# The second layer's 24 modulation pairs, multiplied in the first layer's latent attention instead of the first expert pass's context attention

## The chip, the cores and the metric

One Trainium2 chip, one of its cores. The metric is the device time of one execution in microseconds (us). The kernel before took 2973.94 us, the median of three runs (2970.39 to 2976.0).

## The reference, cut to what matters

A two-layer block over 256 latent and 256 context tokens of width 1024. In each layer the conditioning vectors give six modulation vectors for the latent tokens and six for the context tokens:

```python
mod = (jax.nn.silu(c) @ w_mod[l] + b_mod[l])[:, None, :]      # (1, 6 * 1024), latent
mod_c = jax.nn.silu(c_ctx) @ w_mod[l] + b_mod[l]              # context
sh1, sc1, gt1, sh2, sc2, gt2 = jnp.split(mod, 6, axis=-1)
h = rms_norm(x, g_norm1[l]) * (1.0 + sc1) + sh1
lat = project_heads(h, w_in[l], rope)          # three token mixers share one projection
ya = window_gqa_latent(...); yb = neighborhood_latent(...); yc = diff_attention_latent(...)
x = x + gt1 * merge_branches(lat, ya, yb, yc, ...)
x = x + gt2 * peer_ffn(h2, ...)                # 128 experts' rows for each token
# layer 0 does the same for the context tokens, with context_attention
```

The second layer's `w_mod[1]` is 1024 x 6144 floats, 25 MB. Nothing in it depends on the tokens, so the product can be made anywhere ahead of the second layer's first norm.

## The kernel before, in words

**Stages.** Front (the first layer's modulation and projections), latent attention of layer 0, its merge and output product, then three expert passes (`gather(0)`, latent of layer 0; `gather(1)`, context of layer 0; `gather(2)`, latent of layer 1), with layer 1's attention before the third. An expert pass has 256 picks. For each, GpSimd gathers 128 rows of 2048 floats (1.05 MB) into one of eight slots (L2043); VectorE takes the dot product (L2730), ScalarE the gelu, its weight and a diagonal (L1818, L1820, L1825), TensorE two picks' sums at a time (L1380). Behind the picks the other work is stepped in ticks by generators. `TOKENS_AT` and `PICKS_AT` fix after which pick each tick comes, the same on all engines. In pass 0 this is the whole context path of layer 0: query products, context attention (29 ticks on the 42 picks from 64 to 105), head norm, merge, output product, the queries of pass 1.

**Weights.** All weights come as pairs of 128 x 2048 floats (1.05 MB) through a ring of four buffers. SP issues the loads in one fixed order (`RUNS`); a load waits until the pair four before it is used. Layer 1's 24 modulation pairs stand in that order between the context queries' and the context merge's pairs.

**The moved work.** A group is 512 columns of `w_mod[1]`, two pairs, 12 groups. `second_group` (L1175) multiplies the pairs into PSUM bank 7, 8 matmuls in four column strips of 32 (L675; the trace has two records for each fp32 matmul). ScalarE's `second_row` copies the bank to `mod_row` (L1899). `second_columns` (L1168) turns the row into eight columns of bank 6 with four small matmuls (L1172), and VectorE's `copy_y` copies them to `mod_raw` (L2659). In the kernel before, TensorE does a group after the scores (L1132) of every even tick of the context attention, and the columns ahead of the values (L1165) of every odd one.

**Latent attention of layer 0.** 24 steps: 12 head pairs (units 0 to 3, 4 to 7, 8 to 11 for the three mixers) in two query tiles. TensorE's order in step n is scores of step n + 2 (L958), transposes of n (L970), values of n - 1 (L992). VectorE: maxima of n + 1 (L2279 to L2284), normalising of n (L2294 to L2301), copy of the values of n - 2 (L2308). ScalarE: exponentials of n + 1 (L1664), copy of the transposed probabilities of n (L1676). Units 8 to 11 need half the transposes and values. The values go to columns 0 to 127 of bank 6 in even and bank 7 in odd steps. In this stage SP has the first four merge pairs in the ring and waits for the merge.

Of the kernel before, what the change touches and what calls it, by code (L numbers as in the profile page):

```python
# [165 lines left out]
def _number():  # L166
    at, dram = 0, 0

    def run(count, kind, again=None):
        nonlocal at, dram  # L170
        RUNS.append((at, count, kind, dram if again is None else again))
        at += count
        if again is None:
            dram += count
        return at - count

    first = MOD_PAIRS
    mods = 2 * MOD_FIRST
    run(mods, "mod", again=0)
    QKV_AT.append(at)  # L180
    for j in range(QKV_PAIRS):
        run(1, "dense", again=first + j)
        if j < len(MOD_AFTER):
            run(MOD_AFTER[j], "mod", again=mods)
            mods += MOD_AFTER[j]
    assert mods == MOD_PAIRS
    dram = first + QKV_PAIRS
    merge = dram
    MERGE_AT.append(run(MERGE_PAIRS, "dense"))
    WOUT_AT.append(run(WOUT_PAIRS, "dense"))  # L190
    queries = dram
    WQ_AT.append(run(WQ_PAIRS, "raw"))
    keys0 = dram
    dram += 1
    QKV_AT.append(run(RUN_PAIRS[CTX_Q], "raw", again=first))
    run(MOD_PAIRS, "mod")
    MERGE_AT.append(run(MERGE_PAIRS, "raw", again=merge))
    WOUT_AT.append(run(WOUT_PAIRS, "raw", again=merge + MERGE_PAIRS))
    WQ_AT.append(run(WQ_PAIRS, "raw", again=queries))
    first = dram  # L200
    dram += QKV_PAIRS
    QKV_AT.append(run(RUN_PAIRS[LAT_1], "raw", again=first))
    GATES_AT.append(run(GATE_PAIRS, "raw"))
    QKV_AT.append(run(RUN_PAIRS[LAT_KV], "raw", again=first + FIRST_KEY // 2))
    QKV_AT.append(run(RUN_PAIRS[CTX_1], "raw", again=first + FIRST_KEY // 2))
    MERGE_AT.append(run(BRANCH_PAIRS, "raw"))
    WOUT_AT.append(run(WOUT_PAIRS, "dense"))
    WQ_AT.append(run(WQ_PAIRS, "raw"))
    return at, dram + 1, [keys0, keys0, dram]


TOTAL_PAIRS, DRAM_PAIRS, KEYS_DRAM = _number()
MODS = [p for at, count, kind, _ in RUNS if kind == "mod" for p in range(at, at + count)]
DENSE = [p for at, count, kind, _ in RUNS if kind == "dense" for p in range(at, at + count)]

# [28 lines left out]
def build(nc, x_in, small_in, lambda_in, const_in_dram, rope_in, bias_in, stream_in, experts_in, out):  # L244
# [8 lines left out]
    with ctx:  # L253
# [160 lines left out]
        work = words(F_WORK, 512)  # L414
        hot = words(F_WORK, 512).rearrange("p (h k i) -> p h k i", h=2, k=TOPK)
        mod_rows = words(15872, 4096)
        keys_r = [spare[:, PAIR:2 * PAIR], spare[:, PAIR:2 * PAIR], spare[:, PAIR:2 * PAIR]]
        finals = [at[:, 0:DC * P].rearrange("p (c t) -> p c t", c=DC) for at in (spare, big)]

        arrived = [sem(f"arrived{i}") for i in range(RING)]  # L420
        mod_pair_used = sem("mod_pair_used")
        small_in_sem = sem("small_in_sem")
        const_in_sem = sem("const_in_sem")
        x_in_sem = sem("x_in_sem")
# [191 lines left out]
        @block.sync  # L616
        def _(sp):
            sp.dma_start(small[:, :], small_in).then_inc(small_in_sem, 16)

            sp.dma_start(lambdas_sb, lambda_in).then_inc(lambda_in_sem, 16)  # L620

            def load(p):

                if p >= RING:
                    sp.wait_ge(*used(p - RING))
                sp.dma_start(ring[:, p % RING, :], stream_in[dram_of(p), :, :]).then_inc(arrived[p % RING], 16)

            def load_keys(r):

                if r == 1:  # L630
                    sp.wait_ge(h_ready, 4 * DC)
                else:
                    sp.wait_ge(wout_done, DC * (r + 1))
                sp.dma_start(keys_r[r], stream_in[KEYS_DRAM[r], :, :]).then_inc(keys_in, 16)

            for p in range(TOTAL_PAIRS):
                load(p)
                if p == MERGE_AT[2] + 1:
                    sp.wait_ge(row_used, PICKS)
                    for stored in gate_stored:  # L640
                        sp.wait_ge(stored, 16 * (GATES_1 // STAGED))
                    sp.dma_start(words(DUP, 4096), gate_store[:, 0:4096]).then_inc(gates_back, 16)
                    sp.dma_start(words(ACTS - 256, 2048), gate_store[:, 4096:6144]).then_inc(gates_back, 16)
                if p == WQ_AT[0] + 3:
                    load_keys(0)
                if p == WQ_AT[1] + 3:
                    load_keys(1)
                if p == WQ_AT[2] + 3:
                    load_keys(2)
            for tile in range(2):  # L650
                sp.wait_ge(out_ready, tile + 1)
                sp.dma_start(out[:, :, tile_of(tile)], finals[tile]).then_inc(out_stored[tile], 16)
            for stored in out_stored:
                sp.wait_ge(stored, 16)
# [3 lines left out]
        def _(pe):  # L658
# [285 lines left out]
            def attention(l):  # L944
# [29 lines left out]
                def values(n):  # L974
# [3 lines left out]
                    pe.wait_ge(probt_copied, a + 1)  # L978
                    if a >= 2:
                        pe.wait_ge(y_copied, a - 1)  # L980
                    y = ps[:, 6 + a % 2, 0:P]
                    for m in range(2 if u < 8 else 1):
                        for t in range(nt):
# [9 lines left out]
                                      start=(t == 0), stop=(t == nt - 1))  # L993
                    last.then_inc(y_done, 1)

                pe.wait_ge(proj_copied, PROJ0[RUNS_OF_UNITS] if l else PROJ0[1])
                pe.wait_ge(roped, (l + 1) * len(ROPED))
                pe.wait_ge(v_copied, V0[RUNS_OF_UNITS] if l else V0[1])
# [4 lines left out]
                for n in range(len(steps)):  # L1003
                    if n + 2 < len(steps):
                        scores(n + 2)
                    transposes(n)
                    if n >= 1:
                        values(n - 1)
                values(len(steps) - 1)

            def merge_item(item):
# [109 lines left out]
            def context_attention():  # L1121
# [26 lines left out]
                def values(u):  # L1148
                    a = CTX0 + u
                    pe.wait_ge(probt_copied, a + 1)  # L1150
                    if u >= 1:
                        pe.wait_ge(y_copied, a)
                    second_columns(u)
                    for qt in range(2):
                        y = ps[:, 6, tile_of(qt)]
                        for t in range(2):
# [8 lines left out]
                                last = mm(y[at, :], v, probt_c[:, qt, m, tile_of(t)], start=(t == 0), stop=(t == 1))  # L1165
                    last.then_inc(y_done, 1)

                def second_columns(g):  # L1168
                    pe.wait_ge(mod_row_copied, MOD_GROUPS + g + 1)
                    for u in range(4):  # L1170
                        at = N_LAT + 2 * u
                        last = mm(ps[:, 6, at:at + 2], mod_row[:, g % 2, tile_of(u)], sel, start=True, stop=True)  # L1172
                    last.then_inc(mod_cols_done, 1)

                def second_group(g):  # L1175
                    if g:
                        pe.wait_ge(mod_row_copied, MOD_GROUPS + g)
                    for pair in range(2):
                        mod_pair(MOD_GROUPS + g, pair, 7)

                pe.wait_ge(sides_found, 8)
                pe.wait_ge(proj_copied, PROJ0[CTX_Q + 1])
                for k in range(ATTENTION_TICKS):
                    if k % 2 == 0:
                        if k // 2 in CTX_STEPS:
                            scores(k // 2)
                        if 0 <= k // 2 - 1 < MOD_GROUPS:
                            second_group(k // 2 - 1)
                    else:
                        if (k - 5) // 2 in CTX_STEPS:  # L1190
                            values((k - 5) // 2)
# [289 lines left out]
        def _(act):  # L1481
# [167 lines left out]
            def attention(l):  # L1649
# [18 lines left out]
                def copy_probt(i):  # L1668
# [5 lines left out]
                    if a >= 2:  # L1674
                        act.wait_ge(y_done, a - 1)
                    nc.scalar.activation(probt[:, a % 2, 0:m, 0:nk], ps[:, 4:4 + m, 0:nk], ACT.Copy)\  # L1676
                        .then_inc(probt_copied, 1)

                exps(0)
                for i in range(len(steps)):  # L1680
                    if i + 1 < len(steps):
                        exps(i + 1)
                    copy_probt(i)

            def head_norm(l):
                act.wait_ge(y_copied, STEP0[l] + len(STEPS[l]))
# [183 lines left out]
            def context_attention():  # L1870
# [21 lines left out]
                                         ps[:, 4:6, 0:m * N_CTX].rearrange("p q (m k) -> p q m k", m=m), ACT.Copy)\  # L1892
                        .then_inc(probt_copied, 1)

                def second_row(g):
                    act.wait_ge(mod_group_done, MOD_GROUPS + g + 1)
                    if g >= 2:
                        act.wait_ge(mod_cols_done, len(MOD_PARTS) + g - 1)
                    nc.scalar.activation(mod_row[:, g % 2, :], ps[:, 7, :], ACT.Copy).then_inc(mod_row_copied, 1)  # L1899

                for k in range(ATTENTION_TICKS):
                    if k % 2 == 1:
                        if k // 2 in CTX_STEPS:
                            exps(k // 2)
                        if 0 <= k // 2 - 1 < MOD_GROUPS:
                            second_row(k // 2 - 1)
                    elif k // 2 - 2 in CTX_STEPS:
                        copy_probt(k // 2 - 2)
                    yield
# [158 lines left out]
        def _(dve):  # L2068
# [190 lines left out]
            def attention(l):  # L2259
# [43 lines left out]
                def copy_y(i):  # L2303
                    _, s, u, qt = steps[i]
                    a = STEP0[l] + i
                    dve.wait_ge(y_done, a + 1)
                    t0 = s * N_LAT + qt * P
                    v.tensor_scalar(yt[:, u, t0:t0 + P], ps[:, 6 + a % 2, 0:P], 0.5 if l and u < 8 else 1.0, None, ALU.mult)\  # L2308
                        .then_inc(y_copied, 1)
# [314 lines left out]
            def context_attention():  # L2624
# [31 lines left out]

                def copy_y(u):
                    dve.wait_ge(y_done, CTX0 + u + 1)
                    v.tensor_copy(mod_raw[:, 4 * u:4 * u + 4, :], ps[:, 6, N_LAT:N_LAT + 8].rearrange("p (u s) -> p u s", s=2))\  # L2659
                        .then_inc(mod_cols_copied, 1)  # L2660
                    v.tensor_scalar(yt_c[:, u, :], ps[:, 6, 0:N_LAT], 0.5 if u < 8 else 1.0, None, ALU.mult)\
                        .then_inc(y_copied, 1)

# [324 lines left out]
```

## Time and profile before

| what | value |
|---|---|
| median of three runs (all) | 2973.94 us (2970.39, 2973.94, 2976.0) |
| span of the profiled execution | 2972.4 us |
| its own time | given as that span; the median lies 1.5 us above it |
| mean granted TensorE clock | 0.878 |
| busy share of the span | PE 78%, PEld 45%, DVE 60%, ACT 40%, POOL 29% |
| moved | 1017.59 MB, mean 342 GB/s |
| chain that ended last | PE 48%, DMA 28%, DVE 12%, ACT 6%, POOL 3% |

PE is TensorE's matmuls, PEld its weight loads, DVE VectorE, ACT ScalarE, POOL GpSimd, SP SyncE. A span is from the first to the last instruction. Matmuls are pipelined and their ends are modelled, so busy times of PE overlap; the distance from one instruction's start to the next one's says more. Shares are means over stages with different limits; the rows below are of single stages.

### The profile page before, as it was taken

What the parts mean: (1) busy time and instruction counts of PE and PEld (TensorE: products, weight loads), DVE (VectorE), ACT (ScalarE), POOL (GpSimd) and SP (SyncE); (2) the same over time, 40 slices, a digit from 0 to 9 for tenths busy, and PEclk for the clock granted to TensorE, in tenths of its full rate; (3) what the DMA queues carried; (4) which work ended last, traced back from release to release, by engine and by line L of the source; (5) the groups of instructions that cost most, each with busy time, mean ns of one, the idle gap of its engine ahead of it and who ended that gap; (6) DMA issues with size and microseconds to landing.
All of it is one profiled execution on the core that took longest, in us unless ns stands there. A gap on an engine that the chain in (4) does not pass through costs nothing.

```text
span 2972.4 us, 32849 instructions
## 1 busy us (share of the span) xinstructions
PE 2333.2 (78%) x11156; PEld 1349.1 (45%) x11156; DVE 1794.2 (60%) x4505; ACT 1174.4 (40%) x3338; POOL 868.7 (29%) x794
## 2 busy tenths in 40 slices
PE   5999998877879988956669888877998855555655
PEld 3787897434336644611115555423787511111111
DVE  3328655785665556368876556444665877776554
ACT  4215533334753324334443333333433433433333
POOL 0000001343223334334443333332000444444442
PEclk8999998989979999977779999998999988777777
DMA  7631255999999999999999999996413999999997
GB/s 278 225 129 51 81 175 205 421 360 416 420 421 405 421 421 413 421 361 422 421 420 394 422 417 421 421 421 276 186 61 145 406 422 422 421 415 421 417 422 296
DMA packets 145383, 1017.59 MB, mean 342 GB/s; under 512 B 16064, under 2 KB 21312, under 8 KB 22720
## 3 DMA queue, kind: packets, MB, share of 16 engines
q0 software_dynamic: 112032, 810.08, 66.2%
q1 hardware_dynamic: 29440, 199.59, 17.2%
q10 hardware_dynamic: 3744, 5.83, 0.5%
q8 instruction: 88, 1.44, 0.2%
q14 instruction: 79, 0.65, 0.1%
HBM read 1011.25 MB, written 4.19 MB: 342 GB/s over the span
## 4 chain that ended last, share of the span: by engine, by line
PE 48%; DMA 28%; DVE 12%; ACT 6%; POOL 3%; issue 3%; ACTq 0%; POOLq 0%; SPq 0%; DVEq 0%
DMA att<-experts_in,att 26%; PE ps L1380 14%; DVE att L2730 5%; PE ps L1230 4%; PE ps L663 3%; POOL att L2043 3%; PE ps L665 3%; PE ps L664 3%; DMA ring<-stream_in 2%; PE ps L816 2%; PE ps L992 2%; PE ps L846 2%; PE ps L1292 2%; PE ps L958 1%; PE ps L970 1%
## 5 line engine op out<-in xcount | busy, mean ns | idle before, releaser
L1380 PE MATMUL ps<-att 128*64 128x512 f32 x3072 | 958.4, 757 | 550.4 <-ACT att L1825 550.3
L2043 POOL DMA_INDIRECT att<-experts_in,att x768 | 855.8, 1114 | 1684.6 <-PE ps L1380 1181.2
L2730 DVE CUSTOM_DVE_ANT_0 att<-att 128x1024 f32<-128x1024 f32 x768 | 930.0, 1224 | 577.8 <-DMA att<-experts_in,att 573.2
L1380 PEld LDWEIGHTS ps<-att 128*64 128x64 f32 x3072 | 221.6, 160 | 1154.5 <-ACT att L1825 800.0
L1818 ACT ACTIVATE att<-att 128x1 f32<-128x1 f32 x768 | 154.0, 201 | 923.9 <-DVE att L2730 922.1
L1825 ACT ACTIVATE att<-const,att 128x64 f32<-128x64 f32 x768 | 267.0, 348 | 71.5 <-ACT att L1820 1.1
L1820 ACT ACTIVATE att<-att 128x1 f32<-128x1 f32 x768 | 226.1, 294 | 25.0
L2096 DVE TENSOR_TENSOR ring_lo<-ring,wt_hi 128x2048 fp32r<-128x2048 f32 x41 | 94.0, 2292 | 178.2 <-ACT wt_hi L1494 178.2
L1494 ACT ACTIVATE wt_hi<-ring 128x2048 fp32r<-128x2048 f32 x41 | 78.3, 1910 | 166.2 <-DMA ring<-stream_in 106.0
L663 PE MATMUL ps<-h,wt_hi 128*128 128x256 f32 (+1 forms) x360 | 114.4, 318 | 17.7 <-DVE h L2110 9.0
L664 PE MATMUL ps<-h,wt_hi 128*128 128x256 f32 (+1 forms) x360 | 112.3, 312 | 0.0
L665 PE MATMUL ps<-h,ring_lo 128*128 128x256 f32 (+1 forms) x360 | 112.2, 312 | 0.0
L2031 POOL DMA_DIRECT2D att<-bias_in x16 | 8.9, 556 | 336.2 <-DVE stat L2284 334.5
L846 PE MATMUL ps<-att,ring 128*128 128x256 f32 x384 | 90.1, 389 | 0.0
L1230 PE MATMUL ps<-spare,ring 128*128 128x256 f32 x384 | 88.6, 384 | 0.0
L1292 PE MATMUL ps<-spare,ring 128*128 128x256 f32 x384 | 87.5, 383 | 0.0
L846 PEld LDWEIGHTS ps<-att,ring 128*128 128x128 f32 x384 | 72.3, 193 | 28.6 <-issue 19.4
L663 PEld LDWEIGHTS ps<-h,wt_hi 128*128 128x128 f32 x360 | 71.6, 199 | 27.8 <-DVE ring_lo L2096 14.3
L1230 PEld LDWEIGHTS ps<-spare,ring 128*128 128x128 f32 x384 | 72.2, 191 | 20.7 <-issue 6.5
L1292 PEld LDWEIGHTS ps<-spare,ring 128*128 128x128 f32 x384 | 71.5, 190 | 22.0 <-issue 13.0
L816 PE MATMUL ps<-att,ring 128*128 128x256 f32 x336 | 79.7, 391 | 0.0
L816 PEld LDWEIGHTS ps<-att,ring 128*128 128x128 f32 x336 | 63.5, 194 | 27.7 <-issue 18.7
(293 smaller groups left out, 3407.4 us busy)
## 6 DMA issues: line engine op xcount, KB each, us to landing
ring<-stream_in SPq DMA_DIRECT2D x183, 1024.0 KB, 9.0
att<-experts_in,att POOLq DMA_INDIRECT x768, 12.6
att<-bias_in POOLq DMA_DIRECT2D x16, 256.0 KB, 2.9
spare<-stream_in SPq DMA_DIRECT2D x3, 1024.0 KB, 6.9
gate_store<-att ACTq DMA_DIRECT2D x24, 128.0 KB, 8.1
x<-x_in ACTq DMA_DIRECT2D x1, 2048.0 KB, 8.1
att<-gate_store SPq DMA_DIRECT2D x1, 2048.0 KB, 11.1
att<-gate_store SPq DMA_DIRECT2D x1, 1024.0 KB, 13.2
```

Source lines behind the costliest of these rows:

```text
L663: mm(dst, a[0], b[0], start=start, stop=False)
L664: mm(dst, a[0], b[1], start=False, stop=False)
L665: return mm(dst, a[1], b[0], start=False, stop=stop)
L816: last = mm(ps[:, 2 + i % 2, 0:N_LAT], raw_slot(p0, i * DC + c), h1_plain[:, c, :], start=(c == 0), stop=(c == DC - 1))
L846: last = mm(ps[:, 6 + g % 2, 0:N_LAT], raw_slot(GATES_AT[0], g * DC + c), h1_plain[:, c, :], start=(c == 0), stop=(c == DC - 1))
L1230: last = mm(ps[:, 2 + item % 6, 0:N_CTX], raw_slot(p0, b), src, start=(c == 0), stop=(c == count - 1))
L1292: last = mm(ps[:, pq_bank(r, u), 0:N_LAT], raw_slot(p0, u * DC + c), h2_plain[:, c, :], start=(c == 0), stop=(c == DC - 1))
L1380: last = mm(ps[HALF * s:HALF * (s + 1), d, :], diag[:, (m + s) % DIAGS, :], rows[:, (m + s) % SLOTS, D + 512 * d:D + 512 * (d + 1)], start ...
L1820: nc.scalar.activation(acts[:, n:n + 1], acts[:, n:n + 1], ACT.Copy, scale=gates[:, r % 2, n:n + 1])\
L1825: nc.scalar.activation(diag[:, m % DIAGS, :], fold, ACT.Copy, scale=acts[:, n:n + 1])\
L2043: nc.gpsimd.indirect_dma_start(out=rows[:, m % SLOTS, :], out_offset=None, in_=experts_in, in_offset=bass.IndirectOffsetOnAxis(ap=index[:, ...
L2730: v.tensor_tensor_reduce(out=u_row, in0=u_row, in1=dup[:, n // HK, n % 2, :], scale=1.0, scalar=0.0, op0=ALU.mult, op1=ALU.add, accum_out= ...
```

## The change

The 24 pairs leave the ring's order. They get two buffers of their own, in words that the first layer's attention leaves free, and own semaphores; SP loads two ahead of the merge's first pairs and the others behind the merge's first four, each when the pair two before it is used. A group is multiplied in every even step of the first layer's latent attention, behind the values of the step before, into bank 6. It waits until the values of the step two before are copied out of that bank. ScalarE copies the row behind the transposed probabilities of the same step; the columns go ahead of the values of the even step, and VectorE copies them ahead of these values. In the context attention, group, row, columns and copy go.

```diff
@@ _number
     QKV_AT.append(run(RUN_PAIRS[CTX_Q], "raw", again=first))
-    run(MOD_PAIRS, "mod")
+    second = dram
+    dram += MOD_PAIRS
     MERGE_AT.append(run(MERGE_PAIRS, "raw", again=merge))
@@ build
+        second_pairs = words(C_QY, 2 * PAIR).rearrange("p (b k) -> p b k", b=2)
+        second_in = [sem(f"second_in{i}") for i in range(2)]
+        second_used = sem("second_used")
@@ sync
+            def load_second(q):
+                if q >= 2:
+                    sp.wait_ge(second_used, q - 1)
+                sp.dma_start(second_pairs[:, q % 2, :], stream_in[SECOND_DRAM + q, :, :]).then_inc(second_in[q % 2], 16)
...
             for p in range(TOTAL_PAIRS):
                 load(p)
+                if p == MERGE_AT[0] - 1:
+                    for q in range(2):
+                        load_second(q)
+                if p == MERGE_AT[0] + RING - 1:
+                    for q in range(2, MOD_PAIRS):
+                        load_second(q)
@@ tensor, attention, values(n)
                     pe.wait_ge(probt_copied, a + 1)
                     if a >= 2:
                         pe.wait_ge(y_copied, a - 1)
+                    if l == 0 and n % 2 == 0:
+                        second_columns(n // 2)
...
@@ tensor, attention
+                def second_group(g):
+                    if g:
+                        pe.wait_ge(y_copied, 2 * g - 1)
+                    for pair in range(2):
+                        pe.wait_ge(second_in[pair], 16 * (g + 1))
+                        for k in range(4):
+                            last = mm(ps[32 * k:32 * k + 32, 6, :], cond[:, 4 * pair + k, :],
+                                      second_pairs[:, pair, k * 512:(k + 1) * 512], start=(pair == 0), stop=(pair == 1))
+                        last.then_inc(second_used, 1)
@@ tensor, attention, the loop over steps
                     transposes(n)
                     if n >= 1:
                         values(n - 1)
+                    if l == 0 and n % 2 == 0:
+                        second_group(n // 2)
@@ tensor, context_attention (second_columns moves to attention as it is)
-                    second_columns(u)
...
-                def second_group(g):
-                    if g:
-                        pe.wait_ge(mod_row_copied, MOD_GROUPS + g)
-                    for pair in range(2):
-                        mod_pair(MOD_GROUPS + g, pair, 7)
...
-                        if 0 <= k // 2 - 1 < MOD_GROUPS:
-                            second_group(k // 2 - 1)
@@ scalar, attention (the same leaves context_attention, with bank 7 and mod_group_done)
+                def second_row(g):
+                    act.wait_ge(second_used, 2 * g + 2)
+                    if g >= 2:
+                        act.wait_ge(mod_cols_done, len(MOD_PARTS) + g - 1)
+                    nc.scalar.activation(mod_row[:, g % 2, :], ps[:, 6, :], ACT.Copy).then_inc(mod_row_copied, 1)
...
                     copy_probt(i)
+                    if l == 0 and i % 2 == 0:
+                        second_row(i // 2)
@@ vector, attention, copy_y(i) (the same copy leaves context_attention's copy_y)
+                    if l == 0 and i % 2 == 0:
+                        dve.wait_ge(mod_cols_done, len(MOD_PARTS) + i // 2 + 1)
+                        v.tensor_copy(mod_raw[:, 2 * i:2 * i + 4, :], ps[:, 6, N_LAT:N_LAT + 8].rearrange("p (u s) -> p u s", s=2))\
+                            .then_inc(mod_cols_copied, 1)
```

## Rows read from the trace of the kernel before

**Rows 1.** Stretches: A:B us, their length, then busy us (instructions), clock, DMA share, GB/s
```profile
core 0: us, PE busy (x) PEld busy (x) DVE busy (x) ACT busy (x) POOL busy (x), PEclk, DMA share, GB/s
250.00:306.00 56.00, 56.00 (x500) 44.94 (x499) 50.56 (x125) 39.00 (x85) 3.29 (x6) 1.00 0.10 30
705.00:872.00 167.00, 128.32 (x790) 61.11 (x786) 103.36 (x263) 106.90 (x278) 42.70 (x42) 0.85 1.01 418
```

**Rows 2.** Chain of waits, latent attention, units 0 to 7: start us, us, what
```profile
261.96 1.07 PE ps L958 x8
263.03 1.02 PE ps L970 x8
264.05 1.51 PE ps L992 x16
265.56 1.07 PE ps L958 x8
...
301.63 1.07 PE ps L958 x8
```

**Rows 3.** TensorE in order of time, latent attention, units 8 to 11: start, us [idle before]
```profile
304.73 1.14 PE L958 MATMUL ps<-att 64*128 64x256 f32 x8
305.81 0.66 PE L970 MATMUL ps<-const,att 128*128 128x128 f32 x4
306.30 1.06 PE L992 MATMUL ps<-att 128*128 128x128 f32 x8
307.29 1.14 PE L958 MATMUL ps<-att 64*128 64x256 f32 x8
308.85 0.66 PE L970 MATMUL ps<-const,att 128*128 128x128 f32 x4 [0.43 <-DVE att L2301]
...
311.82 0.66 PE L970 MATMUL ps<-const,att 128*128 128x128 f32 x4 [0.35 <-DVE att L2301]
...
314.80 0.66 PE L970 MATMUL ps<-const,att 128*128 128x128 f32 x4 [0.35 <-DVE att L2301]
```

**Rows 4.** TensorE in order of time, context attention, a moved group in its place
```profile
766.49 1.94 PE L1380 MATMUL ps<-att 128*64 128x512 f32 x8 [1.91 <-ACT att L1825]
768.36 1.14 PE L1132 MATMUL ps<-att 64*128 64x256 f32 x8
769.42 1.92 PE L675 MATMUL ps<-ring,cond 128*32 128x512 f32 x16
771.28 1.05 PE L1172 MATMUL ps<-const,mod_row 128*128 128x2 f32 x8
772.26 1.09 PE L1165 MATMUL ps<-spare,att 128*64 128x128 f32 x16
```

**Rows 5.** Chain of waits, context attention, its moved instructions and two longest transfers
```profile
740.45 0.49 ACT mod_row L1899
...
748.54 1.85 PE ps L675 x16
752.27 0.98 PE ps L1172 x8
...
787.47 24.64 DMA att<-experts_in,att
...
831.90 2.04 PE ps L675 x16
...
847.06 1.80 PE ps L1172 x8
856.60 18.29 DMA att<-experts_in,att
```

**Rows 6.** VectorE's waits, 705 to 872 us: us in total, times, longest
```profile
DVE att L2632 <- PE ps L1132: 26.3, 8, 5.7
DVE mod_raw L2659 <- PE ps L1165: 17.7, 7, 5.0
DVE att L2730 <- DMA att<-experts_in,att: 14.9, 6, 3.7
```

**Rows 7.** TensorE in order of time, context attention, behind a longer wait
```profile
826.21 3.68 PE L1380 MATMUL ps<-att 128*64 128x512 f32 x8 [2.68 <-ACT att L1825]
829.82 2.08 PE L1132 MATMUL ps<-att 64*128 64x256 f32 x8
```

**Rows 8.** The ring's loads (L626), all 183 of them
```profile
DMA to landing us min/median/max: 4.7/9.0/18.0
```

More of the change, by code:

```diff
@@ L208, in _number @@
     WQ_AT.append(run(WQ_PAIRS, "raw"))
-    return at, dram + 1, [keys0, keys0, dram]
-TOTAL_PAIRS, DRAM_PAIRS, KEYS_DRAM = _number()
+    return at, dram + 1, [keys0, keys0, dram], second
+TOTAL_PAIRS, DRAM_PAIRS, KEYS_DRAM, SECOND_DRAM = _number()
 MODS = [p for at, count, kind, _ in RUNS if kind == "mod" for p in range(at, at + count)]
@@ L994, in values, with second_columns @@
                     last.then_inc(y_done, 1)
+                def second_group(g):
[7 more added lines that the diff above has]
+                        last.then_inc(second_used, 1)
+                def second_columns(g):
+                    pe.wait_ge(mod_row_copied, MOD_GROUPS + g + 1)
+                    for u in range(4):
+                        at = N_LAT + 2 * u
+                        last = mm(ps[:, 6, at:at + 2], mod_row[:, g % 2, tile_of(u)], sel, start=True, stop=True)
+                    last.then_inc(mod_cols_done, 1)
                 pe.wait_ge(proj_copied, PROJ0[RUNS_OF_UNITS] if l else PROJ0[1])
@@ L1166, in values @@
                     last.then_inc(y_done, 1)
[L1168 to L1173, printed above, removed]
-                def second_group(g):
-                    if g:
-                        pe.wait_ge(mod_row_copied, MOD_GROUPS + g)
-                    for pair in range(2):
-                        mod_pair(MOD_GROUPS + g, pair, 7)
                 pe.wait_ge(sides_found, 8)
@@ L1893, in copy_probt @@
                         .then_inc(probt_copied, 1)
[L1895 to L1899, printed above, removed]
                 for k in range(ATTENTION_TICKS):
@@ L1904, in context_attention @@
                             exps(k // 2)
-                        if 0 <= k // 2 - 1 < MOD_GROUPS:
-                            second_row(k // 2 - 1)
                     elif k // 2 - 2 in CTX_STEPS:
@@ L2658, in copy_y @@
                     dve.wait_ge(y_done, CTX0 + u + 1)
-                    v.tensor_copy(mod_raw[:, 4 * u:4 * u + 4, :], ps[:, 6, N_LAT:N_LAT + 8].rearrange("p (u s) -> p u s", s=2))\
-                        .then_inc(mod_cols_copied, 1)
                     v.tensor_scalar(yt_c[:, u, :], ps[:, 6, 0:N_LAT], 0.5 if u < 8 else 1.0, None, ALU.mult)\
```

## The prediction, as it was put on record before the changed kernel ran

> **What bounds the kernel now.** I looked first at the clock and at the busy time of each engine by stretch. In the first layer's latent attention (the 24 steps between about 244 and 325 us) TensorE is busy all the time at the full granted clock of 1.00, while the DMA engines work a tenth of the time. In the first expert pass's context attention (picks 64 to 105, about 705 to 872 us) it is the other way round: the DMA engines are full at 418 GB/s, and TensorE, VectorE and ScalarE are busy 128, 103 and 107 of 167 us [rows 1]. So the change carries work from where only the DMA is short to where only the DMA is free, and the question is what paces each stage. The chain of waits tells that. In the latent attention's steps 5 to 16 the chain is TensorE alone: scores 1.07, transposes 1.02, values 1.51, then the next step's scores; 11 steps from 261.96 to 301.63 us, 3.61 us each [rows 2]. From step 17 on (units 8 to 11, half the transposes and values) VectorE sets the pace: TensorE's transposes wait 0.35 to 0.43 us for VectorE in each step, and a step takes 2.98 us [rows 3]. In the context attention the chain runs through all engines in turn; most of it is neither a transfer nor a moved instruction. VectorE lost 14.9 us there to expert rows that had not landed, but 26.3 and 17.7 us to scores and values from TensorE [rows 6].
>
> **What is removed and added.** The 24 pairs are the same matmuls on both sides. Per group of two pairs, the 8 matmuls (16 records) hold TensorE 1.86 us, from 769.42 to the next instruction at 771.28; the four column matmuls hold it 0.98 us, from 771.28 to 772.26 [rows 4]. That is 2.84 us a group, 34 us in 12 groups. ScalarE's row copy and VectorE's copy of eight columns move with them.
>
> **Cost in the latent attention.** A group goes into every even step behind the values of the step before, its columns ahead of the values of the next. Steps 0 to 15 (units 0 to 7; rows 2 show most of them) are paced by TensorE, so 8 groups cost their full 8 x 2.84 = 22.7 us. In steps 16 to 23 TensorE's own sum without waits is scores 1.08 (304.73 to 305.81), transposes 0.49, values 0.99: 2.56 us [rows 3]. Two steps with a group take 2 x 2.56 + 2.84 = 7.96 us, where VectorE's pace was 2 x 2.98 = 5.96: 2.0 us for each of 4 groups, 8 us. Together 31 us. From below: were one group of each kind hidden where the pipeline of steps fills and drains, 31 - 2.84 - 2.0 = 26 us; from above, all 34 us and an estimated 0.3 us at each group for the three new waits (no row shows them), 38 us. I take 31, for the chain rows show no gap.
>
> What lies beside: TensorE waits for the copied value of the step before last and for two loads. Behind it are the next scores, for which VectorE's maxima wait; with 5.0 us a step VectorE has more than a microsecond to spare, so the copy is done in time. ScalarE's row copy waits for the group, and the exponentials of the step after next stand behind it. They come some 3 us later, but VectorE needs them only after the next scores and maxima, which are later by the group too. Both copies I cost at nothing for this reason; if that cover fails the row copies' 0.5 us each [rows 5] would come on the path, 6 us, which the upper end allows for.
>
> **The loads.** Twenty-four of 1 MB are issued by SP. Two go out before the merge weights' first four, long before the attention, in a queue with nothing urgent behind them. The others stand ahead of the fifth merge pair, which waits for the merge anyway. A load landed in 4.7 us at the least, 9.0 us at the median of all [rows 8]. Two of them on an idle DMA take about 4.7 + 2.5 = 7.2 us (1.05 MB at 418 GB/s is 2.5 us), and TensorE comes back after 8 to 10 us. I cost them at nothing.
>
> **Gain in the context attention.** Upper end: if transfers pace it, 24 x 2.5 = 60 us. It can hardly be more, for VectorE's and ScalarE's 103 and 107 busy us, less their copies, leave about 100 us, and so do 42 picks of 1.05 MB at 2.5 us. Lower end: 0, or below if the clock falls (next paragraph). Between them I go by the chain of waits, which names what was late last. Moved instructions are on it ten times: four row copies of 0.49 (2.0), three groups of 1.85, 1.85 and 2.04 (5.7), three column sets of 0.98, 0.98 and 1.80 (3.8): 11.5 us [rows 5]. Two transfers of expert rows are on it with 24.64 and 18.29 us, but that is a latency that begins long before VectorE needs the rows; what VectorE waited for rows is 14.9 us in all [rows 6], and with the rows in time it would wait for scores a little later in some of the six cases. I take 10 us. Against that stands the clock.
>
> After a wait of 2.68 us the next picks' matmuls took 3.68 us and the scores 2.08 [rows 7], after one of 1.91 us they took 1.94 and 1.14 [rows 4]; the first at the low level (1.2 GHz), the second at the high one (2.4). The group that goes away is what filled some of TensorE's waits for ScalarE; such a low stretch costs (3.68 - 1.94) + (2.08 - 1.14) = 2.7 us. I expect two more of them in twelve units: 5.5 us. So the gain is 11.5 + 10 - 5.5 = 16 us, and the other ends are 0 and 60.
>
> The Trainium skill, "TensorE: Matmul & The Clock Gate", section "HAM oscillation — how this bites in real kernels", says that a TensorE that waits between bursts is put back to the lower clock, each burst anew. The two stretches just named agree. It speaks against this change: it takes filler away from a stage with a mean clock of 0.85 and gives it to one that stood at 1.00. By the rule alone nearly every unit would be slow, which is a rival below.
>
> **Sum.** 31 - 16 = +15 us on the profiled execution's span of 2972.4 us, 2987.4; the median of the timed runs lies 1.5 us above that span, so 2989 us, 0.5% slower. Nothing after the two stages changes: the merges behind each have the same loads, and their first four pairs are in the ring before they start, as now.
>
> **Rivals.**
> *The transfers pace the context attention (faster).* For it: the DMA is full over the whole stretch, and the chain has pieces of 24.6 and 18.3 us of expert rows. Against it: VectorE's waits for rows are a third of its waits for TensorE. Its price: each pair taken away saves its 2.5 us, 60 us in all, so 2973.9 + 31 - 60 = 2945 us. The change is faster by over 0.2% as soon as more than 37 us of the 60 come back. The Trainium skill, "Perfetto Trace Analysis", section "Roofline", would have it so: it puts a single core's practical ceiling at its 16 DMA engines' some 435 GB/s, and 418 GB/s is all but there; by that the stretch is bound by bytes, and what else is on its chain doesn't count. Chance 0.20, partial cases included.
> *A wash.* Cost at its lower end, 26 to 28 us, and the chain pieces all come back with VectorE's full 14.9 us and no fall of the clock, 11.5 + 15 = 26: 2974 us. Chance 0.18.
> *The clock eats the gain.* Some eight of twelve units become slow at 2.7 us, 21.6 us, as much as the 21.5 us of chain pieces and row waits: no gain, and 2973.9 + 31 = 3005 us. The same comes out if the two buffers refill too slowly: at 9.0 + 2.5 = 11.5 us a group against 10.1 (two steps of 3.61 and a group of 2.84), 1.5 us in 8 groups and 3.5 in 4, 26 us more, 3015 with the gain kept. Against the second: the DMA is idle there. Chance 0.09 together.
> *That it does not do what it says* would be groups that still wait in the old place; nothing of the kind is in the code.
>
> **How the numbers follow.** The forecast has 0.53: TensorE paces one stage, a chain the other, +6 to +30 us, 2980 to 3004. About 0.2% (6 us) is what a measurement of this kernel can tell from no change. The forecast and the third rival are slower, 0.62; the wash is same, 0.18; the first rival is faster, 0.20. The range goes from cost 26 with a gain of 38 (2962) to cost 38 with no gain (3012), which leaves most of the full transfer case and the slow loads out.
>
> **What would show it.** In the latent attention: transposes of even and odd steps about 10 us a pair apart, then 8, TensorE without idle time, and no wait for a load. From its first scores to its last values about 30 us more. In the context attention: DMA share well below 1, VectorE's waits for rows near nothing, waits for scores still there, a clock below 0.85, and picks 64 to 105 in some 150 us. I am wrong if that stretch comes down to 130 us or less (the transfers paced it), or if the latent attention grows by less than 25 us (TensorE had more room than the chain says).

## The result, and the profile after

| | before | after |
|---|---|---|
| median of the timed runs, 9 of each (lowest to highest) | 2971.5 us (2967.68 to 2977.8) | 2984.13 us (2979.91 to 2989.26) |
| span of the profiled execution | 2972.4 us | 2983.3 us |
| mean granted TensorE clock | 0.878 | 0.876 |

The changed kernel takes 1.0041 of the time of the kernel before, interval [1.0031, 1.0052]: 12.6 us slower, where 15 were forecast. To see where they come from I set the two traces against each other at five points, in us from the start of each span. They are starts of single instructions: transposes (L970 before, L986 after) and VectorE's dot products (L2730 before, L2753 after).

| point | before | after | length, after less before |
|---|---|---|---|
| transposes of step 0 | 244.61 | 242.88 | |
| transposes of step 23 | 322.38 | 348.93 | 77.8 to 106.05, +28.3 |
| dot product of pick 64 | 704.52 | 730.15 | 382.1 to 381.2, -0.9 |
| dot product of pick 106 | 872.43 | 882.83 | 167.9 to 152.7, -15.2 |
| dot product of pick 113 | 893.79 | 902.80 | 21.4 to 20.0, -1.4 |

From pick 113 to the end the difference stays between 8 and 11 us. So two stages make the result, one +28.3, the other -16.6 (to pick 113, when the last ticks' effect is over). Single executions of the kernel before lie 10 us apart here and up to 15 in the experiments below, and pieces in which nothing was changed differ by up to 4 us; what is read from one trace is read with that in mind.

The stretches by engine, with the columns of [rows 1] (the two rows of before stand there), after:

```profile
core 0: us, PE busy (x) PEld busy (x) DVE busy (x) ACT busy (x) POOL busy (x), PEclk, DMA share, GB/s
250.00:317.00 67.00, 67.00 (x601) 48.37 (x601) 45.29 (x119) 36.60 (x79) 3.29 (x6) 1.00 0.63 233
730.00:883.00 153.00, 98.50 (x504) 44.06 (x500) 102.70 (x253) 99.91 (x265) 43.48 (x42) 0.79 0.80 307
```

The latent attention keeps its full clock and TensorE is never idle, while the DMA engines now work there. In the context attention the DMA share is down from 1.01 to 0.80, TensorE's busy time from 128 to 98.5 us, and its clock from 0.85 to 0.79. The chain of waits of the latent attention (start, us, what), which answers to [rows 2]: one even step with a group and the odd one behind it.

```profile
253.70 1.51 PE ps L1010 x16
255.21 1.85 PE ps L1020 x16
257.06 1.07 PE ps L974 x8
258.13 1.02 PE ps L986 x8
259.16 0.79 PE ps L1028 x8
259.95 1.51 PE ps L1010 x16
261.46 1.07 PE ps L974 x8
262.53 1.02 PE ps L986 x8
263.55 1.51 PE ps L1010 x16
265.06 1.85 PE ps L1020 x16
```

It is TensorE alone, as before, with the group (L1020) and the columns (L1028) put in at full length: 255.21 to 265.06, 9.85 us for two steps instead of 7.21. The steps of units 8 to 11, TensorE in order of time, for [rows 3]; an idle time would stand in brackets, and there is none:

```profile
331.52 1.92 PE L1020 MATMUL ps<-att,cond 128*32 128x512 f32 x16
333.38 1.14 PE L974 MATMUL ps<-att 64*128 64x256 f32 x8
334.45 0.66 PE L986 MATMUL ps<-const,att 128*128 128x128 f32 x4
334.94 0.95 PE L1028 MATMUL ps<-const,mod_row 128*128 128x2 f32 x8
335.75 1.14 PE L1010 MATMUL ps<-att 128*128 128x128 f32 x8
336.82 1.14 PE L974 MATMUL ps<-att 64*128 64x256 f32 x8
337.89 0.66 PE L986 MATMUL ps<-const,att 128*128 128x128 f32 x4
338.39 1.06 PE L1010 MATMUL ps<-att 128*128 128x128 f32 x8
339.37 1.92 PE L1020 MATMUL ps<-att,cond 128*32 128x512 f32 x16
```

All waits of TensorE's matmuls from 243 to 352 us (us in total, times, longest): one in the last steps, and one for a row copy. None is for a load; only weight loads into the array waited for one, 2.8 us in 5 cases, and beside the matmuls before them.

```profile
PE ps L986 <- DVE att L2322: 0.6, 1, 0.6
PE ps L1028 <- ACT mod_row L1704: 0.2, 1, 0.2
```

The 24 loads themselves (L644), to compare with [rows 8]:

```profile
DMA to landing us min/median/max: 4.8/6.5/13.2
```

VectorE's waits from 730 to 883 us, with the columns of [rows 6]:

```profile
DVE att L2657 <- PE ps L1169: 32.9, 9, 5.4
DVE att L2684 <- PE ps L1201: 11.2, 5, 6.0
DVE att L2669 <- ACT att L1910: 2.7, 2, 2.1
DVE att L2753 <- DMA att<-experts_in,att: 1.0, 1, 1.0
```

The wait for expert rows is all but gone (14.9 to 1.0 us). The waits for scores and values stay: 44.0 us became 44.1. What they consist of is in the chain of waits, one unit of the context attention after (three dots mark pieces left out):

```profile
797.54 3.68 PE ps L1401 x8
801.23 1.60 PE ps L1169 x8
802.85 1.23 DVE att L2657
...
804.32 1.93 ACT spare L1910 x8
806.26 1.28 ACT L1847
...
808.18 0.35 ACT att L1854
...
809.04 0.36 ACT att L1854
809.44 3.42 PE ps L1401 x8
```

A ring of three engines: two picks' sums, scores, maxima, exponentials, 1.28 us of a table load ahead of the gelu, the diagonals, and the next sums, 11.9 us later. From 733 us to the end of the stretch no transfer stands among the chain's longer pieces any more, nor a moved instruction. TensorE's part of it became slower: before, 8 of the 22 sums (L1380) took more than 2.6 us and the rest mostly 1.94; after it is 12 of 21 (L1401). What they take above 1.94 us each, called their surplus below, is 12.5 us before and 19.8 after. The scores were slow four times in either.

### The profile page after: what moved, and what is told of

Same layout as the page of the kernel before. It is cut to its first block, busy times and chain, and to the rows that moved or that the text cites. A ratio compares the mean times of both kernels' runs of the same rounds, so it can differ in the third digit from the quotient of the medians.

```text
span 2983.3 us, 32861 instructions
## 1 busy us (share of the span) xinstructions
PE 2329.1 (78%) x11156; PEld 1344.2 (45%) x11156; DVE 1795.8 (60%) x4505; ACT 1174.0 (39%) x3338; POOL 861.3 (29%) x794
## 4 chain that ended last, share of the span: by engine, by line
PE 48%; DMA 28%; DVE 12%; ACT 6%; issue 2%; POOL 2%; ACTq 0%; SPq 0%; POOLq 0%; DVEq 0%
DMA att<-experts_in,att 26%; PE ps L1401 14%; DVE att L2753 5%; PE ps L1251 4%; PE ps L679 3%; PE ps L681 3%; PE ps L680 3%; POOL att L2064 2%; DMA ring<-stream_in 2%; PE ps L1010 2%; PE ps L862 2%; PE ps L832 2%; PE ps L1313 2%; PE ps L1300 2%; PE ps L974 2%
## 5 line engine op out<-in xcount | busy, mean ns | idle before, releaser
L1401 PE MATMUL ps<-att 128*64 128x512 f32 x3072 | 965.2, 762 | 568.9 <-ACT att L1854 568.6
L2753 DVE CUSTOM_DVE_ANT_0 att<-att 128x1024 f32<-128x1024 f32 x768 | 930.6, 1224 | 580.4 <-DMA att<-experts_in,att 576.1
L1401 PEld LDWEIGHTS ps<-att 128*64 128x64 f32 x3072 | 222.1, 161 | 1175.3 <-ACT att L1854 823.8
L679 PEld LDWEIGHTS ps<-h,wt_hi 128*128 128x128 f32 x360 | 71.5, 199 | 24.8 <-DVE ring_lo L2117 12.6
## 6 DMA issues: line engine op xcount, KB each, us to landing
att<-experts_in,att POOLq DMA_INDIRECT x768, 12.6
```

The source lines that it names most:

```text
L679: mm(dst, a[0], b[0], start=start, stop=False)
L1401: last = mm(ps[HALF * s:HALF * (s + 1), d, :], diag[:, (m + s) % DIAGS, :], rows[:, (m + s) % SLOTS, D + 512 * d:D + 512 * (d + 1)], start ...
L2753: v.tensor_tensor_reduce(out=u_row, in0=u_row, in1=dup[:, n // HK, n % 2, :], scale=1.0, scalar=0.0, op0=ALU.mult, op1=ALU.add, accum_out= ...
```

## The experiments

Two theories, as the texts below use them. **Chain:** a chain through all engines paces the context attention; the moved instructions stand on it, so their leaving it makes the larger part of the gain, and rows that come in time the rest. **Transfers:** the bytes pace it, so the loads make the whole gain, up to 60 us. A third question is whether the loads cost something in the latent attention. Each kernel below was timed 5 to 12 times; the kernel before, run beside them, had a median of 2972.03 us in the first four experiments and of 2972.18 in the others. "Stretch" is from the dot product of pick 64 to that of pick 106 (before 167.9 us, after 152.7), and "steps" is from the transposes of step 0 to those of step 23 (77.8 and 106.05).

**Leaving the work out in both places.** Not computed: the second layer's modulation.

```diff
-                    if l == 0 and n % 2 == 0:
-                        second_group(n // 2)
...
-                        load_second(q)
```

> The changed kernel with the second layer's modulation left out altogether (no loads, groups, row copies, columns; the second layer's norms then use the first layer's product). It gives cost and gain of the move apart. Theory of the chain (TensorE paces the latent attention, a chain through all engines the context attention): 17 to 20 us below the kernel before, about 2953 us, and the latent attention back at 76 us from the first to the last transposes; so the latent part of the changed kernel costs about 28 us. Theory of the transfers (the bytes pace the context attention): 60 us below, 2912 us.

Measured: 2955.8 us (2952.36 to 2959.72), ratio 0.995 [0.9934, 0.9967]. Steps 77.3, stretch:

```profile
699.00:852.80 153.80, 98.72 (x504) 44.57 (x500) 102.28 (x253) 99.70 (x263) 42.56 (x41) 0.79 0.80 307
```

So all that the pairs cost in their old place is 16.2 us, near the chain theory's 17 to 20 and far from 60, and the changed kernel has taken back just that. What they cost in the new place is 2984.1 - 2955.8 = 28.3 us (28.9 when each is set against the runs of the kernel before made beside it). The two agree with the two stages of the traces, 16.6 and 28.3.

**Old place, work without loads.** The groups stay in the context attention with matmuls, rows and columns, but read `x`, which is resident, instead of the pairs.

```diff
-    run(MOD_PAIRS, "mod")
+    dram += MOD_PAIRS
...
-                        mod_pair(MOD_GROUPS + g, pair, 7)
+                        for k in range(4):
+                            last = mm(ps[32 * k:32 * k + 32, 7, :], cond[:, 4 * pair + k, :],
+                                      x[:, 4 * pair + k, :], start=(pair == 0), stop=(pair == 1))
+                    last.then_inc(mod_group_done, 1)
```

> The kernel before, its 12 groups in their old place in the context attention with all matmuls, rows and columns, but the 24 loads left out: the matmuls read 512 columns of x instead. Chain: rows of experts come in time, about 10 us below the kernel before (2961), and the rest of the gain of e1_none is missing. Transfers: all of what e1_none gains. If only the work counted: as the kernel before.

Measured: 2955.74 us (2952.68 to 2961.39), 0.9947 [0.9931, 0.9963]. The stretch, and VectorE's waits in it:

```profile
696.80:854.20 157.40, 121.77 (x792) 57.90 (x790) 103.34 (x263) 106.59 (x278) 41.73 (x42) 0.90 0.80 305
```

```profile
DVE att L2635 <- PE ps L1132: 25.3, 9, 5.7
DVE mod_raw L2662 <- PE ps L1165: 22.6, 9, 5.0
DVE att L2647 <- ACT att L1884: 2.1, 1, 2.1
DVE att L2733 <- DMA att<-experts_in,att: 2.0, 2, 1.8
```

With all of the work still in place, leaving out its loads gives the 16.3 us that leaving out everything gives: the gain is the bytes. That is the outcome put down for the transfers; the chain theory's 2961 us did not come. No instruction of TensorE waits for a load in this stretch of the kernel before, and the gathers' median time to landing falls from 18.9 to 7.7 us, so the loads cost by making the gathers late. The stretch of this one trace is 10.5 us shorter (11.6 to pick 113), not 16.3, so the work may cost up to some 4 us there; the two medians, 0.06 us apart with intervals of 5 us to either side, neither show that nor exclude it.

**Old place, loads without work.** The pairs come through the ring as before, but each is only touched by one matmul of two columns; row, columns and copies are left out.

```diff
-                        mod_pair(MOD_GROUPS + g, pair, 7)
+                        q = MODS[2 * (MOD_GROUPS + g) + pair]
+                        wait_pair(pe, q)
+                        mm(ps[0:32, 7, 0:2], cond[:, 4 * pair, :], ring[:, q % RING, 0:2], start=True, stop=True)\
+                            .then_inc(*((mod_group_done, 1) if pair else (mod_pair_used, 1)))
```

> The kernel before with the 24 loads in their old place, but hardly any work on them: one matmul of two columns for each pair, no row copies, no columns (the product is left out). Chain: 11.5 us of moved instructions go from the chain and the lower clock takes some 5 back, so 3 to 8 us below the kernel before. Transfers: no change, within 3 us.

Measured: 2970.97 us (2965.36 to 2982.15), 1.0003 [0.9991, 1.0014]. Stretch and VectorE's waits:

```profile
700.10:866.80 166.70, 102.80 (x554) 48.13 (x552) 103.31 (x252) 101.03 (x266) 44.02 (x42) 0.80 1.01 420
```

```profile
DVE att L2726 <- DMA att<-experts_in,att: 22.4, 14, 3.8
DVE att L2630 <- PE ps L1132: 22.1, 7, 5.6
DVE att L2657 <- PE ps L1164: 13.0, 5, 5.5
```

Taking the work away alone gives nothing that can be told from no change, where the chain theory had 3 to 8 us: 26 us of TensorE's busy time are gone, and the waits for rows rise from 14.9 to 22.4 us. The work stood in time that would otherwise have been waited. So neither theory holds as written: the loads make the gain, as the transfers would have it, but it ends at some 16 us, where the ring of engines is what is left on the chain.

**New place, work without loads.** The changed kernel with the groups reading `x`; no pair is loaded.

```diff
-                        pe.wait_ge(second_in[pair], 16 * (g + 1))
...
-                                      second_pairs[:, pair, k * 512:(k + 1) * 512], start=(pair == 0), stop=(pair == 1))
+                                      x[:, 4 * pair + k, :], start=(pair == 0), stop=(pair == 1))
```

> The changed kernel with the groups in the latent attention, but without their 24 loads: the matmuls read x. Chain: the loads are hidden there, so as the changed kernel, 12 us above the kernel before, within 2 us. Rival (two buffers refill too late, or the loads disturb others): several us below the changed kernel.

Measured: 2983.02 us (2978.92 to 2990.03), 1.0039 [1.0025, 1.0052], within 1.1 us of the changed kernel; steps 105.9. The loads are hidden in the latent attention, and the 28 us are TensorE's alone.

**Part of the groups moved.** If the bytes matter only down to the ring of engines, the first pairs to go should give most, and those that go into units 8 to 11 cost least. The others stay where they were. The diff is that of 8 pairs; for 4 and 12 `MOVED` is [20, 22] and [12, 14, 16, 18, 20, 22]. The first and third of the three texts refer to the second, on 8 pairs.

```diff
+MOVED = [16, 18, 20, 22]
...
+    run(2 * STAY, "mod")
...
-                    if l == 0 and n % 2 == 0:
-                        second_group(n // 2)
+                    if l == 0 and n in MOVED:
+                        second_group(MOVED.index(n))
...
+                        if 0 <= k // 2 - 1 < STAY:
+                            old_group(k // 2 - 1)
```

> The same with groups 10 and 11 alone moved, to steps 20 and 22. Cost 2 x 1.9 = 4 us. Two limits: 42 picks and 20 pairs are 155 us of bytes, 12 less than the stretch had, so a gain of about 10, and 6 us below the kernel before. Same worth for each load: gain 3, cost 4, no change.

> Groups 0 to 7 stay in the context attention with their 16 loads through the ring; groups 8 to 11 are multiplied in steps 16, 18, 20 and 22 of the latent attention, where VectorE sets the pace. Two limits in the context attention: its chain of engines (some 150 us once no row is late) and its bytes. 42 picks and 16 pairs at 2.5 us are 145 us, below the chain, so nearly the whole gain of 16 us should come from the 8 loads taken away; cost 4 x 1.9 = 8 us. So some 8 us below the kernel before, about 2964. If each load is worth the same (16 us / 24), the gain is 5 us and the kernel comes out 2 us above the kernel before.

> The same with six groups moved, to steps 12, 14, 16, 18, 20 and 22. Cost 2 x 2.6 + 4 x 1.9 = 13 us. Two limits: the gain was full with four already, 16, so about 3 us below the kernel before, 5 above the split of four. Same worth for each load: gain 8, 5 us above the kernel before.

Measured, with the pairs moved; the last two columns are against the kernel before:

| pairs moved | median us (range) | ratio | steps | stretch |
|---|---|---|---|---|
| 4 | 2967.63 (2962.17 to 2974.68) | 0.9984 [0.9974, 0.9994] | +3.1 | -3.8 |
| 8 | 2970.64 (2965.35 to 2977.84) | 0.9996 [0.9985, 1.0007] | +7.3 | -8.7 |
| 12 | 2969.69 (2960.45 to 2974.57) | 0.9989 [0.9978, 1.0001] | +12.8 | -13.8 |
| 24 | 2984.13 (2979.91 to 2989.26) | 1.0041 [1.0031, 1.0052] | +28.3 | -15.2 |

The stretches, one row for each kernel, for 4 pairs:

```profile
707.40:871.50 164.10, 119.32 (x746) 55.39 (x744) 103.67 (x262) 105.69 (x276) 40.68 (x41) 0.88 1.00 416
```

8 pairs:

```profile
708.30:867.50 159.20, 113.18 (x698) 52.98 (x696) 103.67 (x259) 104.86 (x274) 44.74 (x42) 0.88 0.99 405
```

12 pairs:

```profile
712.80:866.90 154.10, 109.63 (x650) 51.64 (x648) 103.22 (x259) 103.66 (x272) 41.74 (x42) 0.86 0.95 388
```

The first 12 pairs shorten the stretch by some 1.15 us each and the last 12 by 0.1: with the DMA share falling below 1 a floor of some 153 us is reached (151 to 157 in the single traces of kernels without the loads there). The cost goes on: the first 12 cost 12.8 us, which their gain just covers, the last 12 cost 15.5 and give 1.4. So the loss lies in the second half of the pairs, and the medians say the same: 2969.69 us with half of them, 2984.13 with all.

Of the three texts, the one on 8 pairs missed: nearly all of the gain of 16 us was expected in the stretch, which became 8.7 us shorter, and the median is 1.5 us below the kernel before, not 8. The other two came out 4.5 and 2.5 us below, where 6 and 3 were expected. VectorE's waits for rows do not follow the gain step by step: 14.9 us before, 13.4, 16.8 and 3.4 with 4, 8 and 12 pairs moved. Moving four pairs is the only version with an interval below 1. Its 4.5 us are more than its two stages account for (3.1 - 3.8 = -0.7), but its trace is that of its slowest execution (2974.68 us) and cannot be set against its median; they also lie inside the 0.2% that can hardly be told from no change, so I don't call them explained.

**Filler against the low clock.** The changed kernel with 96 matmuls of `x` into a bank that nobody reads, at the moved groups' old place.

```diff
+                        if 0 <= k // 2 - 1 < MOD_GROUPS:
+                            for pair in range(2):
+                                for j in range(4):
+                                    mm(ps[32 * j:32 * j + 32, 7, :], cond[:, 4 * pair + j, :],
+                                       x[:, 4 * pair + j, :], start=(pair == 0), stop=(pair == 1))
```

> The changed kernel, with the groups' 96 matmuls done once more in their old place in the context attention, on x, into a bank that nobody reads; no loads, rows or columns there. Tells whether TensorE's work there costs or, by keeping the granted clock up, even helps. By the two runs with work alone and with neither: within 4 us of the changed kernel, with a clock above its 0.79 in the context attention. If the moved matmuls on the chain (5.7 us) counted and the clock did not: 6 us above it.

Measured: 2981.42 us (2974.68 to 2993.13), 1.0036 [1.0024, 1.0047]. The profiled execution was its slowest. Its stretch:

```profile
730.90:885.50 154.60, 115.31 (x698) 48.66 (x696) 102.59 (x252) 100.45 (x266) 42.10 (x42) 0.85 0.80 303
```

The clock goes from 0.79 back to 0.85, and the time hardly moves: 2.7 us between the two medians, each with an interval of over 3 us to either side. In that trace the sums' surplus falls from 19.8 to 13.4 us, but the stretch is not shorter (154.6 us against 152.7). I read this as the added matmuls taking what the higher clock gives; the two are not tested apart.

## Why the prediction was right

**Cost in the latent attention: 31 predicted, 28.3 measured.** Place and mechanism are as forecast: TensorE alone, no wait for a load, full clock. Step 0 to step 16 grew from 58.0 to 78.7 us, 20.7 where 22.7 were forecast; step 16 to step 23 from 19.75 to 27.35, 7.6 where 8 were. From the first scores (234.27 before, 232.54 after) to the last values (322.87 and 350.69) it is 29.6, for "about 30". Neither sign of being wrong came: this stage grew by more than 25 us, and the other stretch stayed above 130 (152.7). The mis-sized term is the columns: they held TensorE 0.98 us between a group and the values in the context attention [rows 4], and hold it 0.79 between transposes and values here. So a group costs 2.64 us, not 2.84 (8 x 2.64 = 21.1). The group's 1.85 us is the same in both places.

**What was put at nothing.** Row copies and column copies: one wait of 0.2 us. The upper end's 0.3 us at each group for new waits, for which there was no row, did not come either: TensorE's matmuls waited 0.8 us in all. Loads: none, shown by the kernel that leaves them out. The estimate of 7.2 us for two loads compares with a median of 6.5 us for one, and TensorE came back after 9.85 and 7.85 us.

**Gain in the context attention: 16 predicted, 16.2 to 16.6 measured, but with the wrong parts.** The prediction's step was 11.5 for moved instructions that leave the chain, 10 for rows in time, 5.5 off for the clock. After the change the chain has no moved instruction, the row waits fell by 13.9, and slow sums cost 7.3 more (four more of them at some 1.8 us, where two more slow stretches at 2.7 were forecast), so each term is found again. But they aren't separate prices. The 11.5 can't be had alone: without the work, but with the loads, the time is the same, while the slow sums' surplus grows from 12.5 to 20.5 us and the row waits from 14.9 to 22.4. And the loads give more than the 10 put down for rows in time: without them, but with the work, the median is 16.3 us lower, the whole gain. Nor do the pieces of that trace add up to a price: row waits fall by 12.9 us and the surplus from 12.5 to 9.1, waits for scores and values rise from 44.0 to 47.9, and the stretch is 10.5 us shorter. The cause is the bytes; work that fills TensorE's waits is next to free here. The prediction took pieces of the chain for a price, and was saved by setting the clock against them: that 16 meets 16.2 is in part luck, while the cost in the latent attention was right for the reason given.

**The rivals.** Transfers alone would have returned 60 us; they returned 16, of which the second half of the pairs gave 1.4. The Trainium skill's "Perfetto Trace Analysis", section "Roofline", would call the stretch of before, at 418 GB/s, bound by bytes. In these runs fewer bytes paid from 167.9 us down to 154, at less than half of their own time (1.15 us for a pair's 2.5), and there another limit stands. The clock did fall to 0.79, and 12 sums were slow instead of 8, four more where two were forecast; not enough to eat the gain. The Trainium skill's "TensorE: Matmul & The Clock Gate", section "HAM oscillation — how this bites in real kernels", warns of that fall, and the trace agrees with the fall, but not for every burst: 9 of the 21 sums stayed near 1.94 us. The filler shows that mending part of it gives no time here. As for buffers that refill too slowly, 11.5 - 10.1 is 1.4 and not 1.5 us, so that price was 25 and not 26 us; TensorE's matmuls waited for no load. The wash would have come with half the pairs.

**What stays open.** Why the first pairs give 1.15 us each and not the 2.5 us that their bytes take. The two queues in the stretch answer it in part (q0 has the gathers, q1 the weights; packets, MB, share of the engines' time), first before, then with 8 pairs moved:

```profile
q0 software_dynamic: 6027, 43.88, 63.2%
q1 hardware_dynamic: 3600, 26.22, 37.5%
q0 software_dynamic: 6403, 46.57, 71.5%
q1 hardware_dynamic: 2448, 17.83, 26.9%
```

The weights moved 8.4 MB less, but the gathers 2.7 MB more for the same 42 picks: they ran further ahead by two to three picks' rows and took up a third of what was freed. With 4 pairs moved they took 2.2 of 4.2 MB. The 5.7 MB that are left with 8 pairs are 13.6 us at 418 GB/s; the stretch is 8.7 us shorter, and the rest is DMA time no longer filled (405 GB/s). What stops the gathers from running further ahead is not tested. Nor is it shown what the ring of engines would give at a clock of 1.

## What to carry to other kernels

A stage with a full DMA can have a second limit close beneath it: what leaves it pays only down to that limit, so move the part that pays and leave the rest. Before a sum is made from pieces of the chain, ask for each piece what would be late next without it; work that stands in an engine's waits may have next to no price of its own, as here. The price in the new place was readable to a tenth, since one engine was busy there all the time.

## What the runs showed of the hardware

The same 96 matmuls, with their columns and row copies, raise the mean granted clock of the stretch from 0.79 to 0.90 (none against work without loads) and the medians are 2955.8 and 2955.74 us: the higher clock came with no time gained. The eight matmuls in four column strips hold TensorE 1.85 us among 128-row transposes and scores as among the sums of the context attention; the change of shape has no price that a trace shows.
